# Layer norm of a streaming encoder with its work split anew over VectorE, ScalarE and GpSimd

### What is the reference?

```python
def layer_norm(x, g, b):
    mu = jnp.mean(xf, axis=-1, keepdims=True)
    var = jnp.mean(jnp.square(xf - mu), axis=-1, keepdims=True)
    return (xf - mu) * lax.rsqrt(var + LN_EPS) * g + b
...
def sgu_conformer_layer(...):                 # odd layers; even layers have pooling and a short conv
    u, v, gc, a, bglu, gd = split_cols(x @ w_in, ...)
    v = layer_norm(v, sgu_ln_g, sgu_ln_b)     # over 1024 channels
    ...
    z = causal_depthwise_conv(a * jax.nn.sigmoid(bglu), dconv_w, dconv_b)   # 31 taps
    z = jax.nn.silu(layer_norm(z, dnorm_g, dnorm_b))                        # the conv branch
    yd = z * jax.nn.silu(gd)
    return jnp.concatenate([yc, yd], axis=-1) @ w_out
...
for layer in range(4):
    x = layer_norm(DEEPNORM_ALPHA * x + y, ln_g[layer], ln_b[layer])        # the output norm
```

### What was edited?

In the output norm, ScalarE's `rstd*x - mean*rstd` followed by GpSimd's multiplication by the weight becomes one VectorE instruction `(x - mean)*weight` and one ScalarE scaling by rstd; GpSimd keeps the power and the addition of the bias. The product -mean*rstd for the norm of `v` moves from VectorE to GpSimd. In `fin` ScalarE's square root and VectorE's reciprocal of the whole tile become one GpSimd power with the exponent -0.5.

```diff
@@ ln_chain
             ts(mvt[0:n, slot, 1:2], mvt[0:n, slot, 1:2], EPS, None, ALU.add, None, [("mv", slot)], [("mv", slot)])
+            ts(mvt[0:n, slot, 0:1], mvt[0:n, slot, 0:1], -1.0, None, ALU.mult, None, [("mv", slot)], [("mv", slot)])
             tt(mvt[0:n, slot, 2:3], mvt[0:n, slot, 1:2], smalls[0:n, 0:1], ALU.pow, [("mv", slot), "smalls"], [("rs", slot)], eng="pool")
-            ts(mvt[0:n, slot, 3:4], mvt[0:n, slot, 0:1], mvt[0:n, slot, 2:3], -1.0, ALU.mult, ALU.mult, [("mv", slot), ("rs", slot)], [("nm", slot)])
@@ out_item
-            act(r_, r_, AF.Identity, rk + [("rs", slot), ("nm", slot)], rk, scale=mvt[0:n, slot, 2:3], bias=mvt[0:n, slot, 3:4])
-            tt(r_, r_, lng[0:n, :], ALU.mult, rk + ["lng"], rk, eng="pool")
+            stt(r_, r_, mvt[0:n, slot, 0:1], lng[0:n, :], ALU.add, ALU.mult, rk + [("mv", slot), "lng"], rk)
+            act(r_, r_, AF.Copy, rk + [("rs", slot)], rk, scale=mvt[0:n, slot, 2:3])
             tt(r_, r_, lnb[0:n, :], ALU.add, rk + ["lnb"], rk, eng="pool")
@@ pre_odd_item
             ln_chain(slot, 128, [bank(bs[0]), bank(bs[1])], [[("ps", bs[0])], [("ps", bs[1])]])
+            tt(mvt[:, slot, 3:4], mvt[:, slot, 0:1], mvt[:, slot, 2:3], ALU.mult, [("mv", slot), ("rs", slot)], [("nm", slot)], eng="pool")
@@ fin
                 ts(v, v, EPS, None, ALU.add, None, ssq.k(), ssq.k())
-                act(v, v, AF.Sqrt, ssq.k(), ssq.k())
-                P.op("dve", lambda e_: e_.reciprocal(out=v, in_=v), reads=ssq.k(), writes=ssq.k())
+                tt(v, v, smalls[:, 0:1].to_broadcast([128, Wo]), ALU.pow, ssq.k() + ["smalls"], ssq.k(), eng="pool")
```

### What does the profiler show before the change?

How to read it: one execution, slowest core, us unless ns; L and a number is a source line. 1 busy time by engine, 2 the same in 40 slices (tenths; PEclk the granted TensorE clock), 3 DMA queues, 4 the chain that set the end, 5 groups by cost and what they waited for, 6 DMA issues and landing times.

```text
span 5148.6 us, 73616 instructions; the slowest of 8 cores (5114.6 to 5148.6 us)
## 1 busy us (share of the span) xinstructions
PE 4238.7 (82%) x24048; PEld 2342.3 (45%) x24048; DVE 2498.2 (49%) x3517; ACT 1398.8 (27%) x2358; POOL 1016.9 (20%) x1002
## 2 busy tenths in 40 slices
PE   5699598997885869787879999899867887978785
PEld 3344344453533435353545444455444453535352
DVE  2346263673453544544445464665534454454443
ACT  1222122231231322323233222232213232332323
POOL 2141212204021030201121412302120203030202
PEclk9899898998998989998889999999989998989997
DMA  8655725365627456263537556443264453626351
GB/s 156 134 142 130 134 96 124 134 169 128 178 93 145 136 118 179 90 168 102 165 108 163 125 132 135 133 138 125 97 163 131 134 160 105 174 91 175 104 163 66
DMA packets 365224, 688.14 MB, mean 134 GB/s; under 512 B 181378, under 2 KB 202242, under 8 KB 334132
## 3 DMA queue, kind: packets, MB, share of 16 engines
q1 hardware_dynamic: 283972, 512.90, 32.3%
q0 software_dynamic: 80880, 170.53, 18.1%
HBM read 652.33 MB, written 171.18 MB: 160 GB/s over the span
## 4 chain that ended last, share of the span: by engine, by line
PE 36%; DMA 22%; POOL 13%; DVE 10%; issue 8%; SPq 6%; ACT 4%; DVEq 0%; POOLq 0%; ACTq 0%
PE ps L350 35%; DMA zd<-concat 12%; POOL rbuf L359 10%; SPq L374 6%; DVE U L359 4%; DMA czd<-U 4%; ACT rbuf L354 3%; POOL mvt L359 2%; DMA wu_s<-U 2%; DMA wbuf<-w_b 2%; DMA U<-wc_s 1%; DVE stt L483 1%; DVE U L362 1%; ACT U L354 1%; DVE concat L359 1%
## 5 line engine op out<-in xcount | busy, mean ns | idle before, releaser
L350 PE MATMUL ps<-xT,wbuf 128*128 128x384 bf16 (+6 forms) x14080 | 2553.1, 343 | 96.7 <-ACT U L356 91.6
L350 PEld LDWEIGHTS ps<-xT,wbuf 128*128 128x128 bf16 x14080 | 1384.8, 99 | 1213.5 <-issue 151.2
L350 PE MATMUL ps<-wout_bf,concat 128*128 128x512 bf16 (+2 forms) x4192 | 963.1, 391 | 170.9 <-DVE concat L359 127.0
L356 ACT ACTIVATE U<-ps 128x384 bf16<-128x384 f32 (+10 forms) x1192 | 595.7, 510 | 1244.6 <-PE ps L350 1097.1
L350 PEld LDWEIGHTS ps<-wout_bf,concat 128*128 128x128 bf16 (+2 forms) x4192 | 417.1, 100 | 702.1 <-issue 244.0
L350 PE MATMUL ps<-U 128*128 128x192 bf16 (+4 forms) x3040 | 361.3, 284 | 419.9 <-DMA U<-zd 149.3
L350 PEld LDWEIGHTS ps<-U 128*128 128x128 bf16 (+1 forms) x3040 | 313.7, 111 | 474.4 <-issue 454.1
L362 DVE SCALAR_TENSOR_TENSOR concat<-U,ps 128x384 bf16<-128x384 bf16 (+3 forms) x160 | 335.7, 2098 | 362.2 <-PE ps L350 295.7
L354 ACT ACTIVATE rbuf<-rbuf,mvt 128x1024 f32<-128x1024 f32 (+2 forms) x131 | 162.5, 1241 | 1085.5 <-DVE mvt L368 1085.5
L359 DVE TENSOR_TENSOR U<-ps,U 128x384 bf16<-128x384 f32 (+4 forms) x480 | 282.7, 590 | 358.0 <-PE ps L350 291.2
L359 DVE TENSOR_TENSOR U<-U 128x768 f32<-128x768 f32 (+18 forms) x358 | 361.6, 1010 | 114.4 <-ACT U L356 61.8
(11 more groups left out here) (55 smaller groups left out, 2138.9 us busy)
## 6 DMA issues: line engine op xcount, KB each, us to landing
wbuf<-wu_s SPq DMA_DIRECT2D x232, 1024.0 KB, 6.0
U<-wc_s SPq DMA_DIRECT2D x320, 288.0 KB, 4.3
xs_a<-rbuf POOLq DMA_DIRECT2D x65, 512.0 KB, 3.0
rbuf<-xs_a SPq DMA_DIRECT2D x64, 512.0 KB, 4.2
wu_s<-w_o POOLq DMA_DIRECT2D x96, 256.0 KB, 26.0
wc_s<-U SPq DMA_DIRECT2D x64, 288.0 KB, 2.8
rbuf<-xin SPq DMA_DIRECT2D x33, 512.0 KB, 4.0
xb<-xs_a POOLq DMA_DIRECT2D x65, 256.0 KB, 10.3
```

The costliest lines, as they stand in the source:

```text
L350: P.op("pe", lambda e: e.matmul(o, lhsT=lhsT, rhs=rhs, start=start, stop=stop), reads=r, writes=w)
L356: P.op("act", lambda e: e.activation(out=o, in_=i, func=func, scale=scale), reads=r, writes=w)
```

### What were the times without the change?

| what | value |
|---|---|
| time, median of 3 runs | 5188.24 us (5140.42 to 5327.79) |
| the profiled execution's own time | 5150.11 us |
| its span on the slowest core | 5148.6 us |
| busy: TensorE, VectorE, ScalarE, GpSimd | 82%, 49%, 27%, 20% |
| chain that ended last, by engine | PE 36%, DMA 22%, POOL 13%, DVE 10%, issue 8%, SPq 6%, ACT 4% |
| mean granted TensorE clock, slowest core | 0.919 |

### Faster or slower?

The edit cost 19.2% of the run time.

The changed kernel takes 6176.35 us (median of 4 executions, 6167.21 to 6417.9), the kernel before beside it 5200.89 us. The ratio is 1.1916, 95% interval 1.1778 to 1.2054: slower by 19%.

A forecast was written before the change was run, and what follows sets the result against it. It took GpSimd to pace the output stage, VectorE the stage preparing `v`, and the power to hold VectorE and TensorE. 5188 - 105 + 390 gave about 5470 us; it predicted 5450 us, range 5075 to 6150 us.

The forecast's parts named there:

- 60 ns a column: Conv branch's norm: GpSimd's whole-tile power estimated at 60 ns a column, between 2.3 and 559 ns; 50 us for 830 columns.
- about 11 us of each power: Conv branch's norm: about 11 us can pass unnoticed before VectorE, and soon TensorE, stand until GpSimd ends.
- its own formula: Conv branch's norm: a 50 us power costs 39 us more than is hidden, ten times, 390 us in all.
- VectorE waits for rstd: Conv branch's norm: the next subtraction and multiplication need rstd, so VectorE, and soon TensorE, stand until GpSimd ends.
- the gain of the split: Output stage and the stage preparing `v`: the gains, 70 us and near 35 us, enter the sum as 105 us.
- the output norm's part: Output stage: GpSimd loses its 2.35 us weight multiplication, its cycle falls below TensorE's; 70 of 117.5 us waiting return.
- The product's part: Stage preparing `v`: VectorE loses wait and product, gains a negation; about 0.7 us for some 54 blocks, near 35 us.

### Why was the prediction wrong?

The direction was right, slower, but the time, 6176 us, lies above the forecast of 5450 us (its sum gave 5470 us) and just outside its range, which ended at 6150 us.

**The main cause.** GpSimd's power works at 155 to 160 ns a column, so the rstd of a tile takes 123 to 143 us, where VectorE's reciprocal took 4.95 us for 768 columns. TensorE has to stand meanwhile. Ten of them cost 1202 us: the kernel took 6176.35 us, and with square root and reciprocal put back, all else as changed, 4974.79 us. The power alone, put into the kernel before, gave 6364.08 us against 5140 to 5157 us. The matmuls weren't slower there: TensorE was busy for 4230.3 us, after 4238.7 us before.

**The step that failed: 60 ns a column.** The prediction had two rows, 2.3 ns a column for a multiplication and 559 ns for the power of a single column, and set an estimate of 60 ns between them, 50 us a tile. A tile measured 132 us on the mean, about 160 ns a column. The prediction said that the rows can't show which share of the 559 ns is paid once, and that was so: a multiplication of one column took 0.19 us with VectorE idle beside it, the power 0.57 us, and each further column of the power about 0.16 us. With two bounds 240 times apart, the middle wasn't knowledge; the range should have reached further up.

**Right: how a power's length turns into time.** The prediction let about 11 us of each power pass unnoticed and charged the rest ten times. Measured at two lengths: a power of 132 us cost 120 us, one of 41.2 us (256 columns only) cost 29.3 us, so 12 us of each didn't show, within the 2 us a power that single executions leave open (four executions of one kernel lay 23 us apart, for ten powers). With the measured length its own formula gives 10 x (132 - 11) = 1210 us, against 1202 us measured. The prediction gave no working for its 11 us, so that this one number came out is partly luck; and 6 to 8 us of the 12 aren't slack, but the time for which TensorE stood behind the reciprocal that the power replaces (6.31 us for 768 columns, 7.68 us for 896).

**Incomplete: why everything stands.** The prediction named only that VectorE waits for rstd. That wait alone is enough: in two of the ten stages nothing else holds, and TensorE stood 128.6 and 128.2 us. But two other holds are nearly as strong. With an equally long power into a spare tile that nobody reads, the kernel still took 6095.12 us, 1120 us above the 4975 us without it: VectorE's subtraction was held 72.8 us in place of 1.0 us, and the small powers of the norm of `v` stood behind the long one in GpSimd's queue, so that ScalarE waited 132.3 us. In the kernel before with only the power put in, VectorE had no instruction held; it waited 131.7 us for such a small power, and the loss was as large as in the changed kernel. With the unread power moved to where no norm uses GpSimd, the kernel took 5791.21 us, 816 us above: there the hold on VectorE by itself costs two thirds of the full loss, and TensorE's waits for it grew by the same 816 us (876.5 us after 60.0 us). The Trainium skill, page "SBUF — State Buffer", section "Summary: rules for kernel authors", says that a VectorE instruction with two SBUF inputs that issues second, beside a GpSimd instruction that reads SBUF, is fully blocked until that one finishes. The trace agrees that it is held, but not that it is to the end: the subtraction came free 82.9 us into a power of 132.8 us.

**Too small: the gain of the split, 105 us forecast, about 170 us measured.** The forecast was 70 us for the output norm and 35 us for taking the product of mean and rstd off VectorE. With the product back on VectorE and the rest of the split kept, the kernel took 5012.24 us, 128 to 144 us less than before: that is the output norm's part, about twice what was forecast. As forecast, GpSimd no longer sets the pace there: stores came every 7.02 us after 8.49 us, and TensorE's 32 matmuls take 34.70 / 5 = 6.94 us. The waits of TensorE for ScalarE fell by 62 us (117.5 to 55.4 us in the split alone), near the 70 us; the sum had nothing for its other waits and for its busy time. The product's part was near the forecast: 37 us between 5012.24 and 4974.79 us, and a block of `v` took 6.12 us in the kernel before and 5.44 us in the split alone, 0.68 us less where 0.7 us was forecast. (The prediction's parts, 0.87 + 0.21 - 0.15 us, make 0.93 us a block, so its 0.7 us didn't follow from them.) In all, the same matmuls took 4184.2 us after 4238.7 us, 54 us less, with fewer pauses between them and a granted clock of 0.930 after 0.919. That the fewer pauses are why the clock was higher is likely but not isolated by a run.

### What carries over to other kernels?

An operation that is known only at one column has no known price at a thousand: when its place is on the path of an in-order engine, either measure it at the size wanted or give it a range that reaches to its one-column price. A long instruction on GpSimd isn't off the path because nobody needs its result: it delays what stands behind it in the queue, and it holds VectorE's two-input instructions. The good half of a change can be hidden by the bad one: the split of the layer norms alone made this kernel about 3.3% faster (4974.79 us against 5140 to 5157 us).

### What did the runs show of the hardware that was not expected?

- The first instruction of VectorE with two inputs in SBUF that started during a long power was released at nearly the same moment whatever the power's length. In the changed kernel these were a subtraction 82.8 us into one of 122.7 us (2647.12 + 80.42 - 2644.79), 82.9 us into one of 132.8 us, and 83.1 us into one of 143.0 us (1824.76 + 80.59 - 1822.25). Where the power's result was not read, the two-input instructions after it ran at their usual length (1.02 us) while the power went on. Beside the power of 41.16 us, over 256 columns only, it wasn't held, and a subtraction that had started 0.24 us before a power of 123.26 us wasn't either (0.95 us). What sets the 83 us stays open.
- With the unread power in a stage's main part, a one-input instruction, the scaling of 128x32 bf16 in place, is recorded with 121.74 us, up to the end of the 122.69 us power, and TensorE stood 115.78 us behind it. A second such stage shows the same (131.56 us beside 132.83 us). The record of VectorE's next instruction overlaps it from 4148.28, 81.9 us into the power, so which of the two was held to the end isn't certain. A VectorE instruction was. For an instruction that contends with GpSimd's, the Trainium skill, page "SBUF — State Buffer", section "Summary: rules for kernel authors", says that the second to issue is blocked until the first finishes, and these two stages agree with it; why this instruction contended at all, no run shows.
- The interference goes the other way too: GpSimd's power of one column took 0.56 us in the output stage, and 1.26 us where VectorE's subtraction ran beside it. In the kernel with the split alone its mean was 770 ns, after 559 ns before.

```profile
2050.11 1.26 POOL L359 TENSOR_TENSOR mvt<-mvt,smalls 128x1 f32<-128x1 f32 x1 [3.24 <-DVE mvt L366]
2051.52 0.70 POOL L359 TENSOR_TENSOR mvt<-mvt 128x1 f32<-128x1 f32 x1
```

These are two lines of the timeline of the kernel with the split alone, in the stage that prepares `v`; its subtraction ran from 2049.89 to 2050.97.
